# Moving the weight split within a chunk of a sliding-window attention stage, on ScalarE and on VectorE

**Trace summary.** One profiled execution on the slowest core, in us unless ns is written; L12 is line 12 of the kernel. 1 busy time (PEld: TensorE's weight loads), 2 busy tenths in 40 slices (PEclk: granted clock), 3 DMA queues, 4 the chain that ended last, 5 costly groups with the idle time before them and its releaser, 6 DMA issues.

```text
span 2905.5 us, 38451 instructions
## 1 busy us (share of the span) xinstructions
PE 2773.4 (95%) x14094; PEld 2297.0 (79%) x14094; DVE 1632.1 (56%) x2512; ACT 1138.5 (39%) x1782; POOL 161.5 (6%) x192
## 2 busy tenths in 40 slices
PE   7999999989999999999997999999999996999997
PEld 5888888878888888888776888887788885878776
DVE  5666466655566454442585544425666666467774
ACT  4322156554232142321464433213455555245443
POOL 0000000000000000000120000000010010010100
PEclk9999999999999999999997999999999997989998
DMA  5444421213444433332210333331111110111112
GB/s 155 134 133 138 141 73 51 58 51 98 130 136 143 136 109 94 101 101 87 69 44 25 99 94 95 99 99 53 51 37 36 43 36 15 58 44 30 44 30 65
DMA packets 329768, 235.22 MB, mean 81 GB/s; under 512 B 8080, under 2 KB 309264, under 8 KB 329552
## 3 DMA queue, kind: packets, MB, share of 16 engines
q1 hardware_dynamic: 320016, 203.14, 23.6%
q0 software_dynamic: 8512, 28.58, 3.4%
q10 hardware_dynamic: 1152, 2.36, 0.2%
HBM read 231.96 MB, written 2.10 MB: 81 GB/s over the span
## 4 chain that ended last, share of the span: by engine, by line
PE 88%; DVE 6%; ACT 4%; issue 2%; DMA 0%; POOL 0%; ACTq 0%; DVEq 0%; SPq 0%; POOLq 0%
PE ps L434 25%; PE ps L435 24%; PE ps L436 24%; PE ps L704 2%; PE ps L1038 2%; PE ps L1175 2%; PE ps L1013 1%; ACT apr L1805 1%; PE ps L806 1%; PE ps L927 1%; DVE tmp L483 1%; PE ps L810 1%; DVE act_l L1995 1%; PE ps L1155 1%; PE ps L1019 1%
## 5 line engine op out<-in xcount | busy, mean ns | idle before, releaser
L434 PE MATMUL ps<-act_h,wl 128*128 128x512 f32 x2224 | 891.2, 401 | 21.2 <-DVE act_l L1995 19.9
L436 PE MATMUL ps<-act_h,wh 128*128 128x512 f32 x2224 | 868.2, 390 | 0.0
L435 PE MATMUL ps<-act_l,wh 128*128 128x512 f32 x2224 | 867.7, 390 | 0.0
L429 DVE TENSOR_TENSOR wl<-raw,wh 128x1024 fp32r<-128x1024 f32 x382 | 463.5, 1229 | 404.5 <-ACT wh L425 401.7
L425 ACT ACTIVATE wh<-raw 128x1024 fp32r<-128x1024 f32 x382 | 392.8, 1050 | 424.3 <-PE ps L436 343.5
L434 PEld LDWEIGHTS ps<-act_h,wl 128*128 128x128 f32 x2224 | 418.8, 188 | 113.6 <-DVE wl L429 19.9
L435 PEld LDWEIGHTS ps<-act_l,wh 128*128 128x128 f32 x2224 | 419.0, 188 | 89.6 <-issue 7.9
L436 PEld LDWEIGHTS ps<-act_h,wh 128*128 128x128 f32 x2224 | 418.3, 188 | 89.3
L434 PE MATMUL ps<-h_h,wl 128*128 (+1 forms) x704 | 278.4, 396 | 0.0
L435 PE MATMUL ps<-h_l,wh 128*128 (+1 forms) x704 | 278.4, 396 | 0.0
L436 PE MATMUL ps<-h_h,wh 128*128 (+1 forms) x704 | 278.4, 396 | 0.0
(11 more groups left out here) (316 smaller groups left out, 3858.9 us busy)
## 6 DMA issues: line engine op xcount, KB each, us to landing
raw<-in_ffn_w_gate_up SPq DMA_DIRECT2D x176, 512.0 KB, 4.0
raw<-in_ffn_w_down SPq DMA_DIRECT2D x88, 512.0 KB, 3.8
raw<-in_a_w_in SPq DMA_DIRECT2D x32, 512.0 KB, 4.0
wmod<-in_w_mod POOLq DMA_DIRECT2D x48, 256.0 KB, 3.3
xc<-in_w_mod POOLq DMA_DIRECT2D x48, 256.0 KB, 3.2
raw<-in_sb_w_in SPq DMA_DIRECT2D x24, 512.0 KB, 3.9
raw<-in_b_w_in SPq DMA_DIRECT2D x20, 512.0 KB, 4.0
raw<-in_w_o SPq DMA_DIRECT2D x16, 512.0 KB, 3.6
```

Of the source, the lines that this page charges most:

```text
L429: dve.tensor_tensor(wl[:, slot, :], raw[:, slot % RAWS, :], f32(wh[:, slot, :]), ALU.subtract).then_inc(lo_done[slot], 1)
L434: pe.matmul(bank, w_lo, r_hi, start=start, stop=False, skip_group_check=skip)
L435: pe.matmul(bank, w_hi, r_lo, start=False, stop=False, skip_group_check=skip)
L436: return pe.matmul(bank, w_hi, r_hi, start=False, stop=stop, skip_group_check=skip)
```

**Starting point.**

- time, median of 3 runs: 2905.36 us (2903.02 to 2907.33)
- the profiled execution: 2907.33 us, span 2905.5 us
- TensorE matmul (PE) busy: 2773.4 us (95%)
- VectorE (DVE) busy: 1632.1 us (56%)
- ScalarE (ACT) busy: 1138.5 us (39%)
- GpSimd (POOL) busy: 161.5 us (6%)
- granted TensorE clock, mean: 0.976 of full speed
- chain that ended last: PE 88%, DVE 6%, ACT 4%, issue 2%

**Reference program.**

```python
def sliding_window_attention(h, positions, w_in, w_out, q_gain, k_gain, sinks):
    qkv = h @ w_in
    ...
    q = rms_norm(q, q_gain)
    k = rms_norm(k, k_gain)
    cos, sin = rope_angles(positions)
    q = apply_partial_rope(q, ...)
    k = apply_partial_rope(k, ...)
    ...
    scores = jnp.einsum('bntkgd,bnskd->bnkgts', qb, k_band) * (HEAD_DIM ** -0.5)
    scores = jnp.where(mask, scores, -jnp.inf)
    m = jnp.maximum(jnp.max(scores, axis=-1, keepdims=True), sink)
    p = jnp.exp(scores - m)
    probs = p / (jnp.sum(p, axis=-1, keepdims=True) + jnp.exp(sink - m))
    o = jnp.einsum('bnkgts,bnskd->bntkgd', probs, v_band)
    return o.reshape(b, s, SW_Q_HEADS * HEAD_DIM) @ w_out
```

**Modification.** On ScalarE the high part of the weight block is taken after the second four exponentials, the sink terms and the copy of the next query's high part, and no longer before them. On VectorE the low part of the weight block is taken right after the query's scaling (`normed`), before `p_lo(c - 1, 1)` and `sine`; and the first half of the normalising stands before the next query's low part. No instruction is added or left out.

```diff
@@ ScalarE, sliding, chunk(c)
                     exponentials(c, 0)
                     if c:
                         p_hi(c - 1, 1)
-                    if c < 6:
-                        split_hi(act, *loop_half(st, c % 2, (c + 4) // 2))
                     exponentials(c, 1)
                     sink_terms(c)
                     if c < 7:
                         q_hi(c + 1)
+                    if c < 6:
+                        split_hi(act, *loop_half(st, c % 2, (c + 4) // 2))
                     if c < 5:
                         squared(c + 4)
@@ VectorE, sliding, chunk(c)
                         p_lo(c - 1, 0)
                     if c < 6:
                         normed(c + 3)
+                        split_lo(dve, *loop_half(st, c % 2, (c + 4) // 2))
                     if c:
                         p_lo(c - 1, 1)
                     if c < 6:
                         sine(c + 3, 7)
-                    if c < 6:
-                        split_lo(dve, *loop_half(st, c % 2, (c + 4) // 2))
                     inverse(c)
+                    normalise(c, 0)
                     if c < 7:
                         q_lo(c + 1)
-                    normalise(c, 0)
```

**Outcome.** Change in run time: +1.2%.

The changed kernel takes 2939.14 us (median of 4 runs, 2936.72 to 2942.28), the kernel before 2904.19 us beside it (median of 4 runs): ratio 1.0121, 95% interval 1.0108 to 1.0136. The time grew by 35.0 us. The profiled execution took 2937.45 us, span 2935.4 us.

What follows compares the result with a forecast made beforehand. The prediction took TensorE, almost never idle in the middle chunks, to be delayed at once by late VectorE results: 23.5 us of waits plus 10 us of lower clock, 33.5 us, gave 2939 us, range 2929 to 2950 us.

Steps and rivals of the forecast that it cites:

- The wait per chunk: Sliding-window stage, chunks 0 to 5: TensorE waits 3.9 us longer per chunk for late VectorE results, 23.5 us in all.
- The clock: Chunks 1 to 4: the gap of some 4 us lowers TensorE's clock, 2.5 us more each, 10 us.
- a late chunk of the kernel before: Later chunks, said to have such gaps already: products took 5.30 us at granted clock 0.50, against 2.78 us in middle ones.
- The second exponentials: ScalarE, six chunks: if only the 1.05 us earlier exponentials counted, about 2899 us; faster was given 0.02.
- forecast (2918 for 2912 us): Changed kernel, VectorE's split put back: scores about 1.4 us late in chunks 1 to 4, 2.2 in chunk 0; 2912 us.

**Why the prediction was right, and where its terms were off.**

The prediction said 2939 us (2929 to 2950), slower with a chance of 0.97; the kernel went from 2904.19 to 2939.14 us.

**The main cause.** The kernel lost 35.0 us chiefly because the change puts VectorE's low-part split, whose input ScalarE now makes 2.4 us later, ahead of two results for which TensorE's value products wait: the second low part of the probabilities and the sine product. VectorE works in the order of its program: in chunk 1 of the changed kernel it stood from 1477.95 to 1483.12 us for the high part, though the input of the probabilities' low part lay ready from 1479.70 us on. TensorE stood 3.72 to 3.75 us in each of chunks 1 to 4, where it had not waited there before. With the weight split alone put back in VectorE's order, the changed kernel took 2918.10 us, 21 of the 35 us less. The Trainium skill, "TensorE: Matmul & The Clock Gate", in the table at its head, says that the queue of VectorE is strictly first in, first out; the trace agrees, with 5.17 us idle ahead of the split.

**It takes both halves.** With only ScalarE's high-part split moved, the kernel took 2909.03 us against 2905.06 us, 4.0 us more; with only VectorE's low-part split moved, 2917.68 us, 12.6 us more; together, with the swap of the normalising and the next query's low part, 35.0 us more. The swap was not tried alone. Alone, the late high part holds up the value products of chunks 1 to 4 not at all (no wait in the trace), and alone, the early split finds its high part 2.4 us sooner (VectorE stood 2.72 us and not 5.17 us, TensorE 1.45 us and not 3.75 us).

**The wait per chunk.** The prediction said 3.9 us in each of six chunks, 23.5 us. The traces show 3.65 us more in chunk 0 (TensorE's wait before the scores went from 1.71 to 5.36 us), about 3.75 us in each of chunks 1 to 4, and 5.4 us more in chunk 5 (from 1.1 to 6.5 us): 24 us. The term that was mis-sized is chunk 5: it has no projection, so TensorE comes to the value products early; it waited there before too, and now waits out the delay as well. The 3.9 us there had been taken over from a chunk in which TensorE arrives later. That the sum of the waits comes so close is in part luck: chunk 5 was 1.5 us over, and the other five were 0.15 to 0.25 us under.

**The clock.** The prediction added 10 us, 2.5 us for the value products of each of chunks 1 to 4, as if they ran at half clock from end to end, at 5.30 us. It took this from a late chunk of the kernel before, of which it said that it had a gap of some 4 us already; that row lies in chunk 6, and the wait ahead of it was 2.13 us. The sum held, its layout did not, and that the totals agree owes something to luck. The stage grew by 33.5 us, of which 24 us are waits, so 9.5 us are left; with matmuls added to fill the gap in chunks 0 to 4 of the changed kernel it took 2929.28 us, 9.9 us less, and the value products of chunks 1 to 4 ran at full clock in 3.0 us. In the changed kernel they took 4.2 to 4.5 us, 1.3 to 1.6 us more than before and not 2.5 us, because the granted clock fell after they had begun and came back in some chunks before they ended. Most of the rest lay in scores, for which the prediction had nothing: those of chunks 1, 2 and 5 took 2.93 us instead of 1.66 to 1.69 us. The scores of chunk 1 ran at half clock behind chunk 0's wait of 5.36 us; the stretches of the value products of chunk 1 and of the scores behind them show 0.66 and 0.57, means of time at full and at half clock. The Trainium skill, "TensorE: Matmul & The Clock Gate", section "What's actually happening", names two levels, 1.2 and 2.4 GHz, and says that "the default state is throttled, and activity releases the throttle". The trace agrees in that the two stretches behind chunk 1's gap of 3.75 us show 0.66 and 0.57, and the same products behind a gap of 0.33 us, filled with matmuls, show 1.00.

**What gave nothing back.** The second exponentials no longer stand behind the 1.05 us split on ScalarE, which the prediction priced, had it counted, at 2899 us. It did not count: in chunks 0 to 5 TensorE's long waits ended with results of VectorE, 21.4 us in all for the sine product and 5.4 us for the query's low part.

**The swap.** The prediction had nothing for the swap of the first normalising and the next query's low part. From the scores of chunk 2 on the changed kernel shows no cost of it, as these scores start without a wait behind the slow value products. In chunk 0, which has no value products, it does count: the normalising stands ahead of the query's low part, for which the scores of chunk 1 waited 5.36 us.

```profile
1465.31 1.93 DVE L2325 TENSOR_SCALAR sw_pr<-sw_pr,sw_rc 128x256 f32<-128x256 f32 x4
1467.16 0.68 DVE L2297 TENSOR_TENSOR sw_q_l<-tmp,sw_q_h 128x512 fp32r<-128x512 f32 x1
...
1467.89 1.22 PE L891 MATMUL ps<-sw_k_h,sw_q_l 64*128 64x128 f32 x8 [5.36 <-DVE sw_q_l L2297]
```

How much of this wait is the swap's own was not measured. Where the value products start on time the swap sets the start of the scores in the later chunks too: with ScalarE's move and the swap, and without VectorE's move of the split, the kernel took 2918.10 us, with ScalarE's move alone 2909.03 us, 9 us less.

**What to carry to other kernels.**

Before moving an operation forward in an engine's order, look at when its input is made and at who waits for the operations that it passes: an operation that waits holds up everything behind it on its engine. Moving producer and consumer in opposite directions can cost more than the two moves singly: here 35.0 us against 4.0 and 12.6 us, with a swap beside them that was not measured alone. On a stage that keeps TensorE full, price a new gap twice, once by its length and once by the matmuls behind it that run at a lower granted clock.

**What the runs showed of the hardware.**

A wait of TensorE before the scores of only 1.33 to 1.37 us could be followed by a lower granted clock or not: with VectorE's split put back in the changed kernel, the stretch from the scores on showed 1.00 in chunk 2 and 0.71 in chunk 3, behind waits of 1.37 and 1.33 us. Why it fell in the one and not in the other is not shown. From scores to scores chunk 2 took 15.96 us and chunk 3 17.52 us, with waits of the same length. A wait of 1.3 us was thus followed by 1.6 us more in one chunk than in the other. This is part of why this kernel came out 6 us slower than forecast (2918 for 2912 us).

VectorE and GpSimd held each other up. In chunk 2 of the kernel before, GpSimd's rotary sum (1488.29 to 1490.50) overlapped VectorE's weight split and took 2.21 us, and VectorE's addition of 128x8 elements behind the split took 1.06 us and ended with it. In chunk 1 of the changed kernel the split was over before the sum began, and the sum took 1.29 us; the addition took 0.16 us, and the first normalising beside the sum 1.96 us instead of 1.14 us. With VectorE's split moved alone, the query's low part met the sum and took 1.69 us instead of 0.64 us. The Trainium skill, "SBUF — State Buffer", section "Who interferes with whom", says that VectorE and GpSimd share one pair of ports and that whoever comes second stands until the other is done; these durations agree with it. In the changed kernel it counted only in chunk 0, where the normalising that took 1.93 us beside the sum is part of the 5.36 us for which the scores waited; from chunk 2 on the scores started without a wait.
